# Low parts of two token sums made by GpSimd, weight sums reordered, a convolution moved to PSUM and two products copied by ScalarE

**Trace summary.** The page is one execution under the profiler, slowest core; times in us unless marked ns, Lnnn a source line. Parts: engine busy times, 40 slices in busy tenths (PEclk is TensorE's granted clock), DMA queues, the critical chain, the costliest instruction groups (busy, mean ns, idle before and its releaser), DMA issues.

```text
span 1664.7 us, 25247 instructions; the slowest of 8 cores (1648.3 to 1664.7 us)
## 1 busy us (share of the span) xinstructions
PE 1610.9 (97%) x10460; PEld 1248.8 (75%) x10460; DVE 1007.8 (61%) x1182; ACT 658.7 (40%) x924; POOL 675.6 (41%) x359
## 2 busy tenths in 40 slices
PE   7999999989899998999999999999999999999997
PEld 5777788867776766788888888888777678565775
DVE  5577789732255789877777777723443433323887
ACT  5344411142334465443434443523423430053786
POOL 2433442122322315987888887344444164000000
PEclk9999999989999999999999999999999999999999
DMA  6133353444525641222222231655322111783994
GB/s 194 51 95 95 95 167 92 119 130 138 139 79 167 202 151 39 87 91 76 76 89 77 76 117 64 238 178 192 126 89 89 51 64 64 226 280 121 327 327 152
DMA packets 93217, 217.61 MB, mean 131 GB/s; under 512 B 28200, under 2 KB 34728, under 8 KB 93104
## 3 DMA queue, kind: packets, MB, share of 16 engines
q1 hardware_dynamic: 60304, 176.77, 33.2%
q10 hardware_dynamic: 32800, 39.23, 6.8%
HBM read 180.81 MB, written 35.13 MB: 130 GB/s over the span
## 4 chain that ended last, share of the span: by engine, by line
PE 88%; DVE 5%; issue 3%; ACT 2%; POOL 1%; DMA 1%; SPq 0%; DVEq 0%; ACTq 0%; POOLq 0%
PE ps L1308 23%; PE ps L907 16%; PE ps L1328 14%; PE ps L1386 4%; PE ps L1601 4%; PE ps L1121 3%; PE ps L1463 3%; PE ps L1024 3%; PE ps L1254 3%; PE ps L1267 2%; PE ps L1057 1%; PE ps L964 1%; PE ps L1410 1%; PE ps L1477 1%; DVE own_lo L1704 1%
## 5 line engine op out<-in xcount | busy, mean ns | idle before, releaser
L877 POOL TENSOR_TENSOR w_lo<-w_raw,w_hi 128x1024 fp32r<-128x1024 f32 x99 | 254.7, 2573 | 323.8 <-ACT w_hi L2594 321.3
L824 POOL TENSOR_TENSOR w_hi<-w_raw,cst 128x1024 fp32r<-128x1024 f32 x33 | 85.6, 2593 | 280.7 <-PE ps L907 142.3
L2594 ACT ACTIVATE w_hi<-w_raw 128x1024 fp32r<-128x1024 f32 x66 | 69.8, 1059 | 261.5 <-PE ps L1328 166.0
L907 PE MATMUL ps<-u_hi,w_hi 128*128 128x512 f32 x432 | 138.8, 403 | 11.3 <-DVE w_lo L1704 10.3
L907 PE MATMUL ps<-u_lo,w_hi 128*128 128x512 f32 x432 | 134.2, 392 | 0.0
L907 PE MATMUL ps<-u_hi,w_lo 128*128 128x512 f32 x432 | 134.0, 391 | 0.0
L907 PEld LDWEIGHTS ps<-u_hi,w_hi 128*128 128x128 f32 x432 | 81.1, 190 | 35.3 <-DVE w_lo L1704 10.3
L1328 PE MATMUL ps<-u_hi,w_hi 128*128 128x512 f32 x256 | 100.8, 394 | 0.0
L1328 PE MATMUL ps<-u_lo,w_hi 128*128 128x512 f32 x256 | 99.6, 389 | 0.0
L1328 PE MATMUL ps<-u_hi,w_lo 128*128 128x512 f32 x256 | 99.6, 389 | 0.0
L1308 PE MATMUL ps<-token_sums_hi,h_rounded 128*128 128x512 f32 x272 | 89.3, 400 | 6.7 <-POOL h_rounded L837 6.7
(11 more groups left out here) (426 smaller groups left out, 4178.1 us busy)
## 6 DMA issues: line engine op xcount, KB each, us to landing
w_raw<-weights SPq DMA_DIRECT2D x142, 512.0 KB, 3.6
ring<-own_weights SPq DMA_DIRECT2D x114, 512.0 KB, 13.2
f_scr<-sq ACTq DMA_DIRECT2D x22, 512.0 KB, 2.7
u_whole<-f_scr SPq DMA_DIRECT2D x32, 256.0 KB, 4.3
x<-xT SPq DMA_DIRECT2D x8, 512.0 KB, 12.9
o_scr<-o_st ACTq DMA_DIRECT2D x16, 256.0 KB, 4.5
o<-o_scr SPq DMA_DIRECT2D x4, 1024.0 KB, 10.6
h<-xT SPq DMA_DIRECT2D x16, 256.0 KB, 6.6
```

What stands on the lines that cost most here:

```text
L824: return nc.gpsimd.tensor_tensor(dst, src, ones, ALU.mult)
L877: nc.gpsimd.tensor_tensor(lo[:], w_raw[s][:], hi[:].bitcast(F32), ALU.subtract).then_inc(w_ready, 1)
L907: ins = mm(acc[:, c], w[s][:, k, :], x[:, c], start=start and j == 0, stop=stop and j == 2)
L2594: A(weights_at(n)[0][:], w_raw[raw_slot(n)][:], ACT.Copy).then_inc(*a_wh.inc("hi"))
```

**Starting point.**

| what | value |
|---|---|
| median of 3 runs | 1670.47 us (1669.79 to 1671.98) |
| profiled execution, its own time | 1666.52 us |
| its span, slowest core (core 6) | 1664.7 us |
| spans of the 8 cores | 1648.3 to 1664.7 us |
| TensorE matmul busy | 1610.9 us, 97% |
| VectorE busy | 1007.8 us, 61% |
| ScalarE busy | 658.7 us, 40% |
| GpSimd busy | 675.6 us, 41% |
| granted TensorE clock, slowest core | 0.990 |

**Task.**

```python
def _channel_mixer(hn, w_up, ffn_conv_w, ffn_conv_b, w_down):
    f = jnp.einsum('btd,df->btf', hn, w_up)
    f = _causal_dwconv(f, ffn_conv_w) + ffn_conv_b
    gate, up = jnp.split(f, 2, axis=-1)
    return jnp.einsum('btf,fd->btd', jax.nn.gelu(gate) * up, w_down)
```

**Patch.** GpSimd makes the low parts of the third and fourth token sums, ahead of its first weight pair. In each pair it makes s4 and the low parts of s2 and s1 before s3 and the low part of s3. The convolution of the second plain strip has its running sums in the PSUM banks `ps[2]` and `ps[3]`. In the first pair ScalarE copies the first two products out of PSUM (into `m1_st` and `v_st`) before it stores strip 0, and VectorE adds the two copies.

```diff
--- before.py
+++ after.py
@@ -523,7 +523,7 @@
         a_h1 = steps("act_h1", ["hi"])
 
         d_f = steps("dve_f", ["evg", "evu", "cg2", "cg3", "cu2", "cu3", "prod"])
-        a_f = steps("act_f", ["cg1", "cu1", "gelu"])
+        a_f = steps("act_f", ["cg1", "cu1", "gelu", "m2"])
         def again(old, names, rounds):
 
             return Steps(old.sem, names, offset=old.offset + rounds * len(old.names) * old.streams)
@@ -534,10 +534,11 @@
         f_in, F_IN = blk_w_in + blk_x_in, 16
         w_landed += inv_in
         x12_done = a_zero
-        d_ts, d_tl = again(d_cv, ["t1", "t2", "t3", "t4"], CONV // P), again(d_inv, ["lo1", "lo2", "lo3", "lo4"], 2)
+        d_ts, d_tl = again(d_cv, ["t1", "t2", "t3", "t4"], CONV // P), again(d_inv, ["lo1", "lo2"], 2)
+        l_tl = again(p_tp, ["lo3", "lo4"], NCH)
         a_th = again(a_xt, ["hi1", "hi2", "hi3", "hi4"], 2)
-        st_sum, st_high = again(p_w, ["s1", "s2", "s3", "s4"], NP), again(a_kk, ["a11", "a12", "s1", "s2", "s3", "s4", "a22"], NP)
-        st_low = again(a_w, ["a11", "a12", "s3", "s2", "s1"], NP)
+        st_sum, st_high = again(p_w, ["s1", "s2", "s4", "s3"], NP), again(a_kk, ["a11", "a12", "s1", "s2", "s3", "s4", "a22"], NP)
+        st_low = again(a_w, ["a11", "a12", "s2", "s1", "s3"], NP)
         st_used = again(p_pre, list(PRODUCTS), NP)
         d_s = again(d_pre, ["g0", "v", "w", "t", "u1", "g1", "sg", "u0", "su", "cg2", "cg3", "cu2", "cu3", "prod"], NP)
         a_s1, a_sg = again(p_of, ["s1"], NCH // 2), again(a_pre, ["cg1", "cu1", "gelu"], NP)
@@ -850,12 +851,13 @@
                 added("s1", a21, a22, ALU.add)
                 pool.wait_ge(*st_sum.at(q, "s1"))
                 added("s2", whole("s1"), a11, ALU.subtract)
+                pool.wait_ge(*st_sum.at(q, "s2"))
+                added("s4", a12, whole("s2"), ALU.subtract)
+                pool.wait_ge(*st_sum.at(q, "s4"))
+                low("s2", whole("s2")).then_inc(*st_low.inc("s2"))
+                low("s1", whole("s1")).then_inc(*st_low.inc("s1"))
                 added("s3", a11, a21, ALU.subtract)
                 low("s3", whole("s3")).then_inc(*st_low.inc("s3"))
-                pool.wait_ge(*st_sum.at(q, "s2"))
-                added("s4", a12, whole("s2"), ALU.subtract)
-                low("s2", whole("s2")).then_inc(*st_low.inc("s2"))
-                low("s1", whole("s1")).then_inc(*st_low.inc("s1"))
                 low("s4", whole("s4")).then_inc(w_ready, 1)
                 low("a22", a22).then_inc(w_ready, 1)
 
@@ -879,6 +881,13 @@
             pool.wait_ge(consts_in, 16)
 
             for n in range(2, UNITS):
+                if n == U_ST:
+                    for j in range(4):
+                        for i in (2, 3):
+                            pool.wait_ge(*a_th.at(j, f"hi{i + 1}"))
+                            hi, lo, whole = (t_hi[:, i, j, :], t_lo[:, i, j, :], t_whole[:, i, j, :]) if i < 3 else \
+                                (h_r[:, j, 0:HT], h_r[:, j, HT:], h[:, j, HT:])
+                            nc.gpsimd.tensor_tensor(lo, whole, hi.bitcast(F32), ALU.subtract).then_inc(*l_tl.inc(f"lo{i + 1}"))
                 if U_ST <= n < U_D:
                     if (n - U_ST) % 2 == 0:
                         weight_pair((n - U_ST) // 2)
@@ -1280,6 +1289,8 @@
 
             def bank_read(u):
 
+                if u == 1:
+                    return a_f.at(0, "m2")
                 return d_s.at(u // 7, ("g0", "v", "u1", "t", "g1", "u0")[u % 7 - 1]) if u % 7 else a_s1.at(u // 7, "s1")
 
             def weight_pair(q):
@@ -1300,7 +1311,9 @@
                         ("m4", t4n, (w_ready, n + 2)))):
                     pe.wait_ge(*ready)
                     if q == 0 and i == 2:
-                        pe.wait_ge(*d_tl.at(3, "lo4"))
+                        pe.wait_ge(*d_tl.at(3, "lo2"))
+                    if q == 0 and i == 4:
+                        pe.wait_ge(*l_tl.at(3, "lo4"))
                     pe.wait_ge(*bank_free(i))
                     hi, lo, _ = st_slot(7 * q + i)
                     for k in range(4):
@@ -2067,10 +2080,9 @@
 
             def token_lows(j):
 
-                for i in range(4):
+                for i in range(2):
                     dve.wait_ge(*a_th.at(j, f"hi{i + 1}"))
-                    hi, lo, whole = (t_hi[:, i, j, :], t_lo[:, i, j, :], t_whole[:, i, j, :]) if i < 3 else (h_r[:, j, 0:HT], h_r[:, j, HT:], h[:, j, HT:])
-                    lo_of(lo, whole, hi).then_inc(*d_tl.inc(f"lo{i + 1}"))
+                    lo_of(t_lo[:, i, j, :], t_whole[:, i, j, :], t_hi[:, i, j, :]).then_inc(*d_tl.inc(f"lo{i + 1}"))
 
             def taps(p, j, dst, src, steps_, rnd, names):
 
@@ -2089,13 +2101,16 @@
 
             def plain_conv(p):
 
+                gate_, up = (ps[2], ps[3]) if p else (cg, cu)
                 dve.wait_ge(*a_f.at(p, "cg1"))
-                taps(p, 0, cg, fpg, d_f, p, ("cg2", "cg3"))
+                taps(p, 0, gate_, fpg, d_f, p, ("cg2", "cg3"))
                 dve.wait_ge(*a_f.at(p, "cu1"))
-                taps(p, 1, cu, fpu, d_f, p, ("cu2", "cu3"))
+                taps(p, 1, up, fpu, d_f, p, ("cu2", "cu3"))
                 dve.wait_ge(*d_f.at(p, "cu3"))
                 dve.wait_ge(*a_f.at(p, "gelu"))
-                V.tensor_tensor(cu[:], cu[:], cg[:], ALU.mult).then_inc(*d_f.inc("prod"))
+                if p:
+                    dve.wait_ge(f_out, F_OUT + 16 * p)
+                V.tensor_tensor(cu[:], up[:], cg[:], ALU.mult).then_inc(*d_f.inc("prod"))
 
             def combined_pair(q):
 
@@ -2111,7 +2126,12 @@
                     dve.wait_ge(*st_used.at(q, name))
                     return st_bank(q, name)
 
-                step("g0", g0, m1_st[:], bank("m2"), ALU.add)
+                if q == 0:
+                    dve.wait_ge(*a_f.at(0, "m2"))
+                    step("g0", g0, m1_st[:], v_st[:], ALU.add)
+                    dve.wait_ge(*d_s.at(0, "g0"))
+                else:
+                    step("g0", g0, m1_st[:], bank("m2"), ALU.add)
                 step("v", v_st[:], m1_st[:], bank("m6"), ALU.add)
                 dve.wait_ge(*d_s.at(q, "v"))
                 step("w", g1, v_st[:], bank("m5"), ALU.subtract)
@@ -2828,7 +2848,7 @@
 
                 if p < PLAIN:
                     act.wait_ge(*d_f.at(p, "cg3"))
-                    A(cg[:], cg[:], ACT.Gelu_apprx_tanh).then_inc(*a_f.inc("gelu"))
+                    A(cg[:], (ps[2] if p else cg)[:], ACT.Gelu_apprx_tanh).then_inc(*a_f.inc("gelu"))
                 else:
                     act.wait_ge(*d_s.at(p - PLAIN, "cg3"))
                     A(cg[:], ps[2][:], ACT.Gelu_apprx_tanh).then_inc(*a_sg.inc("gelu"))
@@ -2845,9 +2865,7 @@
                 if p < PLAIN:
                     act.wait_ge(*d_f.at(p, ("evg", "evu")[j]))
                     if p:
-                        act.wait_ge(*d_f.at(p - 1, "prod"))
-                    if p and j:
-                        act.wait_ge(f_out, F_OUT + 16 * p)
+                        dst = ps[2 + j]
                 else:
                     dst = ps[2 + j]
                     act.wait_ge(*d_s.at(p - PLAIN, ("sg", "su")[j]))
@@ -2874,6 +2892,17 @@
             sum_highs(0, ("a11", "a12", "s1", "s2"))
             gelu(0)
             sum_highs(0, ("s3", "s4"))
+
+            def first_product(q):
+
+                act.wait_ge(*st_used.at(q, "m1"))
+                if q:
+                    act.wait_ge(*d_s.at(q - 1, "v"))
+                A(m1_st[:], st_bank(q, "m1"), ACT.Copy).then_inc(*a_s1.inc("s1"))
+
+            first_product(0)
+            act.wait_ge(*st_used.at(0, "m2"))
+            A(v_st[:], st_bank(0, "m2"), ACT.Copy).then_inc(*a_f.inc("m2"))
             f_spill(0)
             sum_highs(0, ("a22",))
             for j in range(2):
@@ -2883,10 +2912,8 @@
                     first_tap(q + PLAIN - 1, 1)
                 if q + 1 < NST:
                     sum_highs(q + 1, ("a11",))
-                act.wait_ge(*st_used.at(q, "m1"))
                 if q:
-                    act.wait_ge(*d_s.at(q - 1, "v"))
-                A(m1_st[:], st_bank(q, "m1"), ACT.Copy).then_inc(*a_s1.inc("s1"))
+                    first_product(q)
                 if q + 1 < NST:
                     sum_highs(q + 1, ("a12",))
                 gelu(q + PLAIN - 1)
```

**Effect.** Run time stayed within half a per cent, up by 0.32%.

| | before | changed |
|---|---|---|
| first comparison, median of 20 runs | 1671.47 us | 1675.45 us |
| ratio, 95% interval | | 1.0032 [1.002, 1.0044] |
| span of the profiled execution, slowest core | 1664.7 us | 1672.3 us |
| mean span of the eight cores | 1656.7 us | 1664.4 us |
| granted clock of the eight cores | 0.990 to 0.996 | 0.981 to 0.991 |

The changed kernel is slower by 0.32%, some 4 to 5 us. Executions in which a whole die fell far behind are left out of every ratio here.

A forecast was written before the change was run, and what follows sets the result against it. TensorE was taken as the bound, with 8.7 us of pauses to win at most; about 1 us more at one pause, 2.5 for 2.0 us at the other and 1 us back summed to about zero: 1670.3 us, between 1663.5 and 1675.5.

The forecast's parts named there:

- The third product: First strip pair: low s2 lands at about 666 against 664.8; the 6.7 us pause partly moves ahead, growing about 1 us.
- The seventh product: First pair: ScalarE's copies come late, the third product's bank frees at about 680.3, wanted at 677.8; 2.5 us wait replaces 2.0.
- The sum of the first pair: First strip pair: longer waits for GpSimd and VectorE, with 1 us back, sum to about zero.
- fewer restarts and orders that fit better: First strip pair: a gain of 1 us set against the longer waits.
- The named way to a faster end: First strip pair: GpSimd gets through its lows with less hindrance, both pauses shrink, and the time is 1665 us.
- both pauses: First strip pair: TensorE waits 6.7 us for GpSimd's low s2 and 2.0 us for VectorE's `g0`, together 8.7 us.
- the first pause: First strip pair: TensorE's 6.7 us wait for GpSimd's low s2, which the third product needs; forecast not to be removed.

**Why the forecast was near on the work and missed the time.**

The forecast was 1670.3 us, no change, with 50% on "within 0.2%" and 20% on slower. Measured was 1675.45 us against 1671.47, a ratio of 1.0032 [1.002, 1.0044].

**The main cause.** The changed kernel is slower by 0.32%. About a quarter of that is work: it is 1.0 to 1.3 us longer (459.0 to 460.3 us from the up projection to the down projection on one chip, 459.3 to 460.3 on a second), 0.07% of the time. Run side by side on those two chips, with no lowered clock in any trace, the kernels were equal: 1.0001 [0.999, 1.0012] and 1.0002 [0.9993, 1.0011]. The remaining quarter of a per cent goes with the clock granted to TensorE. In the changed kernel's profile of the first comparison each core ran 58 to 120 us at 0.81 of full clock, and its stages are longer where those stretches lie. Behind the down projection, in code that wasn't touched, it took 370.9 us, and 362.9 us in the same kernel on the next chip. Core by core, pairs 2 to 19 took 348.6 us on the four cores that had no 0.81 there at all, and 357.1 and 357.5 us on those that had 69.1 us of it.

**What is not shown** is why the clock cost the changed kernel more than the kernel before. The kernel before met something of the kind too: its 20 executions had a median of 1671.47 us, 8 us more than the 1663.2 us on the next chip, and even the fastest (1669.64 us) was slower than its profiled one (1666.52 us), so its profile without 0.81 doesn't stand for them. The changed kernel lost 12 us between the same chips. On a third chip 8 of 19 executions of the kernel before had a pair of cores at 0.973 to 0.979 and took 17 us more; the four such executions of the changed kernel were all longer still, 1680.0 us against 1675.9 in the mean. Whether the change draws more of the lowered clock, or only makes it dearer, stays open: no execution of the kernel before with the lowered clock was traced.

**The step that failed.** The forecast summed the waits around the first pair, set the result beside the old median, and put nothing for TensorE's clock, without a reason: the kernel was to be granted the same clock as before. In its place the runs showed mean clocks of 0.981 to 0.991 in the profile after and 0.990 to 0.996 in the profile before, and some 3 to 4 us of difference that the work doesn't explain and that goes with the clock. That the range, 1663.5 to 1675.5, holds the time by 0.05 us is luck: the waits were wrong by less than 2 us, and the same kernel differs by chip by 8 to 12 us.

**The third product.** Forecast: fourteen GpSimd steps instead of eight ahead of the low part of s2, each slowed by VectorE, so that it lands 1.2 us later than before and the pause stays. Right: the third product starts 0.7 us later after the up projection begins (74.1 us instead of 73.4), with 1.5 to 2.3 us of waiting in front of the first product and 5.2 in front of the third (3.7 on the cores where the first product itself ran slowly), against 6.7 in one piece. The durations were near too: token lows at 1.74 us on GpSimd (forecast 1.65) and 1.71 on VectorE (1.73), taps at 2.26 (2.28).

**The seventh product.** Forecast: the wait for VectorE's addition `g0` at the sixth product goes, and one of 2.5 us appears at the seventh. Right in place, but the size was too large: 1.3 us on the average core. VectorE got to its second convolution late for the reason forecast: it sat idle 5.15 us behind ScalarE, which waited for the sum s3. With the old order of the sums put back the wait at the seventh product was gone.

**The sum of the first pair.** Forecast: about zero, of which 1 us was set back for fewer restarts and orders that fit better, from no row. That 1 us did not show: TensorE's waits around the first pair add up to 7.7 us before and 8.3 after on the average core of one chip, and the second pair starts 0.6 us later (91.0 and 91.6 us after the up projection begins); on another chip it starts 0.3 us later.

**The term that was left out.** The forecast took pairs 2 to 20 as unchanged. Eighteen of them are (348.6 us in both); the last one takes 20.07 us instead of 19.33. Making s3 last keeps ScalarE waiting in front of its first tap, 2.5 us later in the pair, and in the last pair nothing takes that up. With the old order of the sums put back it took 19.33 us again, on all eight cores.

**The named way to a faster end** was that both pauses shrink because GpSimd is hindered less. With the eight token lows given back to VectorE the first pause did all but vanish (0.5 us left of 6.7), yet the second pair started only 1.1 us earlier than in the kernel before: the wait at the seventh product grew to 6.0 us, because VectorE had no free moment, and the product after that wait ran at 1.2 GHz for part of its time, 4.7 us instead of 2.8. So the new order removes the pause only if GpSimd isn't given the token lows, and then VectorE is the one that is late.

**What to carry to other kernels.**

A pause of the bounding engine that is removed at one place is won only if the engine that feeds the next place is early enough; here VectorE's serial work set the start of the seventh product, 1.3 us late with half of the token lows on GpSimd and 6.0 us late with all of them on VectorE. When a reordering of a periodic loop is harmless by its slack, look at the last round, where something else uses that slack. And when the whole effect in question is below 0.5%, compare stage times of undisturbed cores before explaining a ratio: here 8.2 us of the difference between two profiles stood in code that nobody had changed. Ask as well whether the profiled execution is like the timed ones; the one of the kernel before was faster than all 20.

**What the runs showed of the hardware.**

**A third clock, by pairs of cores.** Besides 1.00 and 0.5 the records hold a granted clock of 0.81. In the first comparison's profile of the changed kernel it came on all cores, in stretches of 4 to 37 us, and the two cores of each pair (0 and 1, 2 and 3, 4 and 5, 6 and 7) had the same stretches: 5, 7, 8 and 17 of them. In another execution it came on cores 4 and 5 alone, once, for about 160 us (means of 0.976 and 0.975, their neighbours on the same die at 0.993 and 0.992). None of the six profiled executions on two further chips had it. The Trainium skill, page "TensorE: Matmul & The Clock Gate", Part 1, section "Seeing it yourself", describes a limiter on peak current at 13/16 of the clock, which takes a whole die once three of its cores run dense matmuls and holds while the load lasts. The level agrees (13/16 = 0.81), and a whole die is on record near it too: cores 4 to 7 at means of 0.813 to 0.820 in one execution of the kernel before (1883.8 us). The rest doesn't agree: here all eight cores run dense matmuls, and in 109 of the 199 executions with clocks on record every core keeps a mean of 0.989 or more; the clock falls on two cores of a die alone; and it rises again under the same load (core 5 from 850 to 1050 us: TensorE busy throughout, at 1.00). The measurement decides for this case.

**VectorE and GpSimd slow each other in SBUF.** With all 16 token lows on VectorE they took 1.7 us each where GpSimd was at work too, and 0.6 where it was idle (core 3):

```profile
643.07 5.18 DVE L1707 TENSOR_TENSOR token_sums_lo<-token_sums_whole,token_sums_hi 128x512 fp32r<-128x512 f32 x3
...
649.88 1.88 DVE L1707 TENSOR_TENSOR token_sums_lo<-token_sums_whole,token_sums_hi 128x512 fp32r<-128x512 f32 x3
```

Two taps with both tensors in SBUF took 4.52 us beside GpSimd; with the running sum in PSUM they took 2.62, while GpSimd went on at 1.3 us a step. The Trainium skill, page "VectorE: DVE Perf Modes", section "Two Vector instructions with no wait between them", says that VectorE reads a second SBUF tensor through an interface shared with GpSimd. The traces agree.

**Half clock behind a pause.** After 5.2 us of waiting the third product took 4.2 to 5.3 us instead of 2.8, after 6.0 us the seventh took 4.7 on the average core: such a pause cost 1.4 to 2.5 us more than its length. A shorter one cost this on some cores only. After 1.3 us of waiting the seventh took 2.8. Behind the 1.5 to 2.3 us in front of the first product, that product took 2.9 us on 16 of the 24 cores of three traces, and 4.1 to 4.5 on the other 8.
